# Weaving the down tiles of one block of tokens into the gate and up tiles of the next

**Trace summary.** One profiled execution on the slowest core, in us unless ns is written; L12 is line 12 of the kernel. 1 busy time (PEld: TensorE's weight loads), 2 busy tenths in 40 slices (PEclk: granted clock), 3 DMA queues, 4 the chain that ended last, 5 costly groups with the idle time before them and its releaser, 6 DMA issues.

```text
span 2292.2 us, 34118 instructions
## 1 busy us (share of the span) xinstructions
PE 2207.0 (96%) x11074; PEld 1266.3 (55%) x11075; DVE 791.6 (35%) x1723; ACT 372.1 (16%) x850; POOL 362.0 (16%) x2322
## 2 busy tenths in 40 slices
PE   6999999999999999999999999999999899999987
PEld 3464458888644688998888533333333233333323
DVE  1133655555571435874115322121112112111212
ACT  3222212111000322220224211000001000000001
POOL 0000020000001000000000033343333233333332
PEclk9999999999999999999999999999999999999999
DMA  9721242222485706558851499899899989989997
GB/s 380 257 73 57 90 149 92 87 79 88 162 254 175 255 3 204 173 165 291 269 186 68 184 411 422 353 422 422 361 419 422 421 358 422 422 356 422 422 422 301
DMA packets 196207, 602.77 MB, mean 263 GB/s; under 512 B 11042, under 2 KB 128034, under 8 KB 146850
## 3 DMA queue, kind: packets, MB, share of 16 engines
q1 hardware_dynamic: 193296, 598.64, 68.2%
q10 hardware_dynamic: 2834, 3.06, 0.4%
HBM read 600.62 MB, written 1.05 MB: 262 GB/s over the span
## 4 chain that ended last, share of the span: by engine, by line
PE 80%; DMA 11%; SPq 4%; DVE 2%; ACT 1%; issue 1%; POOL 0%; ACTq 0%; DVEq 0%; POOLq 0%
PE bank L372 52%; PE bank L929 27%; DMA wring<-in_w_gu 10%; SPq L2309 4%; DMA wring<-in_ev_w_in 1%; ACT big L1158 1%; DVE wring L1584 1%; PE bank L1018 1%; DVE hT L1584 0%; ACT tmp L1158 0%; PE bank L1011 0%; PE bank L680 0%; DVE big L1590 0%; POOL hT L2272 0%; PE bank L474 0%
## 5 line engine op out<-in xcount | busy, mean ns | idle before, releaser
L929 PE MATMUL bank<-wring,big 128*64 128x512 f32 x3456 | 773.4, 596 | 42.2 <-DMA wring<-in_w_gu 33.2
L929 PEld LDWEIGHTS bank<-wring,big 128*64 128x64 f32 x3456 | 234.9, 137 | 530.2 <-issue 410.0
L372 PE MATMUL bank<-hT,wring 128*128 128x256 f32 (+2 forms) x1888 | 452.9, 394 | 5.6 <-ACT hT L1158 3.0
L372 PEld LDWEIGHTS bank<-hT,wring 128*128 128x128 f32 x1888 | 321.6, 192 | 119.6 <-issue 88.8
L372 PE MATMUL bank<-big,wring 128*128 128x256 f32 (+1 forms) x1096 | 341.8, 473 | 0.0
L2295 POOL COPY big<-hT 128x8 f32 x2240 | 312.9, 201 | 108.8 <-issue 108.8
L372 PEld LDWEIGHTS bank<-big,wring 128*128 128x128 f32 x1096 | 207.5, 190 | 130.3 <-issue 114.0
L372 PE MATMUL bank<-wring 128*128 128x256 f32 (+1 forms) x1408 | 246.0, 328 | 2.0 <-DVE wring L1584 1.9
L372 PEld LDWEIGHTS bank<-wring 128*128 128x128 f32 x1408 | 216.0, 191 | 21.4 <-DVE wring L1584 2.6
L1158 ACT ACTIVATE big<-bank 128x256 f32<-128x256 f32 (+3 forms) x240 | 89.9, 390 | 753.3 <-PE bank L1011 385.1
L1587 DVE TENSOR_SCALAR big<-bank 128x512 f32<-128x512 f32 (+1 forms) x74 | 50.2, 678 | 446.5 <-PE bank L929 445.0
(11 more groups left out here) (169 smaller groups left out, 1222.1 us busy)
## 6 DMA issues: line engine op xcount, KB each, us to landing
wring<-in_w_gu SPq DMA_DIRECT2D x256, 1024.0 KB, 19.0
wring<-in_w_down SPq DMA_DIRECT2D x128, 1024.0 KB, 18.8
wring<-in_ffn_w_up SPq DMA_DIRECT2D x44, 1024.0 KB, 5.1
wring<-in_mod_w SPq DMA_DIRECT2D x24, 1024.0 KB, 14.9
wring<-in_mod_w SPq DMA_DIRECT2D x48, 512.0 KB, 4.5
wring<-in_ffn_w_down SPq DMA_DIRECT2D x16, 1024.0 KB, 5.3
wring<-in_w_ada SPq DMA_DIRECT2D x16, 1024.0 KB, 5.2
wring<-in_w_in SPq DMA_DIRECT2D x14, 1024.0 KB, 11.9
```

Source lines behind the costliest of these rows:

```text
L372: ins = pe.matmul(o, l, r, start=start, stop=stop, skip_group_check=True)
L929: ins = pe.matmul(o, l, r, start=start, stop=stop, skip_group_check=True)
```

**Old kernel.**

| what | value |
|---|---|
| time, median of 3 runs | 2289.09 us (2288.22 to 2292.54) |
| span of the profiled execution | 2292.2 us |
| TensorE busy | 2207.0 us (96%) |
| matmuls with expert tiles, `bank<-wring,big` 128x512 | 3456, 773.4 us (36 blocks of 96) |
| chain that ended last | TensorE 80%, DMA 11%, SyncE's queue 4% |
| loads of `in_w_gu` and `in_w_down` | 256 and 128 of 1024 KB |
| HBM read | 600.62 MB |

**Reference program.**

```python
def moe_ffn(h, w_router, b_router, w_gu, b_gu, w_down, b_down):
    ...
    top_val, top_idx = lax.top_k(logits, TOP_K)
    gates = jax.nn.softmax(top_val, axis=-1)
    ...
    def expert_block(args):
        xblk, e = args
        hg = xblk @ w_gu[e] + b_gu[e]
        x_glu, x_lin = hg[:, :D_FF], hg[:, D_FF:]
        x_glu = jnp.minimum(x_glu, SWIGLU_LIMIT)
        x_lin = jnp.clip(x_lin, -SWIGLU_LIMIT, SWIGLU_LIMIT)
        act = x_glu * jax.nn.sigmoid(SWIGLU_ALPHA * x_glu) * (x_lin + 1.0)
        return act @ w_down[e] + b_down[e]
    yb = lax.map(expert_block, (xb, blk_e))
    y = yb.reshape(P, D) * gate_pad[:, None]
    out = jnp.zeros((T + 1, D), y.dtype).at[tok_pad].add(y)[:T]
```

**Patch.** TensorE no longer does d0 to d3 at the end of a block. It does them in the next turn of the loop, in the order g0, d0, g1, d1, g2, d2, g3, d3, g4, g5, g6, g7 (d of the block before, g of this one); after the last block the four d tiles stand alone. The first block counts `moe_used` as if d tiles stood in it. SyncE's order of loads stays, but it waits for each place by the new order: the d places of an expert are free only in the block after its last one. The transposes of the activations end the turn, the flip of the gates stands behind g4, and VectorE takes the result of the down product after the selections.

```diff
+        WOVEN = [("g", 0), ("d", 0), ("g", 1), ("d", 1), ("g", 2), ("d", 2), ("g", 3), ("d", 3),
+                 ("g", 4), ("g", 5), ("g", 6), ("g", 7)]
+        FREED_BY = {tile: n + 1 for n, tile in enumerate(WOVEN)}
...
             with pe.Fori(1, nblk) as b:
+                last_e = pe.value_load(itab[0:1, 1, bass.ds(b - 1, 1)], min_val=0, max_val=NE - 1)
                 e = pe.value_load(itab[0:1, 1, bass.ds(b, 1)], min_val=0, max_val=NE - 1)
 
                 pe.wait_ge(G("m_xg"), b + 1)
-                gate_up(range(2), e, G("moe_used"))
-                pe.wait_ge(G("m_gs"), b)
-                flip(bank[7], SGS.rearrange("p t s -> p (t s)"), 2, G("m_gt"))
-                gate_up(range(2, 8), e)
+                for n, (kind, t) in enumerate(WOVEN):
+                    if kind == "d":
+                        down(t, last_e, b)
+                    else:
+                        gate_up(t, e, G("moe_used") if n and WOVEN[n - 1] == ("d", 3) else None)
+                    if (kind, t) == ("g", 4):
+                        pe.wait_ge(G("m_gs"), b)
+                        flip(bank[7], SGS.rearrange("p t s -> p (t s)"), 2, G("m_gt"))
...
                 turn_act(1)
-                down(e, b + 1)
             pe.wait_ge(G("m_xg"), nblk + 1)
+            pe.wait_ge(G("m_ac"), nblk * 2)
+            for t in range(4):
+                down(t, NE - 1, None)
...
-                take_y(b)
                 gselect(ep, b - 1, b)
                 dve.wait_ge(G("m_rows"), b + 2)
                 select(es, b + 2)
+                take_y(b)
...
+            def used(s, last_block):
+
+                if s < GUC:
+                    sp.wait_ge(G("moe_used"), last_block * RING + FREED_BY["g", s])
+                else:
+                    sp.wait_ge(G("moe_used"), last_block * RING + (RING + FREED_BY["d", s - GUC]))
...
-                    sp.wait_ge(G("moe_used"), done * RING + (s + 1))
+                    used(s, done)
```

More of the change, by code:

```diff
@@ L1027, in token_ids, with gate_up, down @@
                         G("m_rows") if tt else inc)
[L1029 to L1054, removed]
+            def gate_up(t, e, first=None, second=None):
+                ws = wslot(t, e)
+                for q in range(4):
+                    inc = (first, second, None, G("moe_used"))[q]
+                    if t == 7 and q % 2:
+                        inc = G("m_glu") if q == 1 else G("m_lin")
+                    xmm(halves(bank[4 + q // 2], q % 2), kchunk(XG, t), ws[:, T2 * q:T2 * q + T2], False, t == 7, inc)
+            def down(s, e, n):
+                if n is not None and s < 2:
+                    pe.wait_ge(G("m_ac"), (n - 1) * 2 + (s + 1))
+                ws = wslot(GUC + s, e).rearrange("p (j n) -> p j n", j=2)
+                for j in range(2):
+                    k = 2 * s + j
+                    for i in range(2):
+                        last = j == 1 and i == 1
+                        xmm(halves(bank[6], i), kchunk(AC, k), ws[:, j, T2 * i:T2 * i + T2], k == 0, k == 7,
+                            (G("m_y") if s == 3 else G("moe_used")) if last else None)
             def scatter(inc=None, halfway=None):
@@ L1073, in _, with gate_up_first @@
             pe.wait_ge(G("m_xg"), 1)
-            gate_up(range(1), 0)
+            first_block = [WOVEN.index(("g", t)) - (WOVEN.index(("g", t - 1)) if t else -1) for t in range(8)]
+            def gate_up_first(t):
+                gate_up(t, 0, None, G("moe_used") if first_block[t] == 2 else None)
+            gate_up_first(0)
             pe.wait_ge(G("routed"), 1)
@@ L1077, in _ @@
             mm(bk[:, 0:ROUTE], ones[0:NE, :], routed, True, True, fl)
-            gate_up(range(1, 8), 0)
+            for t in range(1, 8):
+                gate_up_first(t)
             pe.wait_ge(G("gates"), 1)
@@ L1099, in _ @@
             pe.wait_ge(G("m_xg"), 2)
-            turn_act(1)
+            token_ids(3, None)
             pe.wait_ge(G("m_lin_in"), 1)
@@ L1103, in _ @@
             bias()
-            down(0, 1, range(2))
-            token_ids(3, None)
-            down(0, 1, range(2, 4))
+            pe.wait_ge(G("m_tok"), 1)
+            turn_act(1)
             with pe.Fori(1, nblk) as b:
+                last_e = pe.value_load(itab[0:1, 1, bass.ds(b - 1, 1)], min_val=0, max_val=NE - 1)
                 e = pe.value_load(itab[0:1, 1, bass.ds(b, 1)], min_val=0, max_val=NE - 1)
                 pe.wait_ge(G("m_xg"), b + 1)
-                gate_up(range(2), e, G("moe_used"))
-                pe.wait_ge(G("m_gs"), b)
-                flip(bank[7], SGS.rearrange("p t s -> p (t s)"), 2, G("m_gt"))
-                gate_up(range(2, 8), e)
+                for n, (kind, t) in enumerate(WOVEN):
[6 more added lines that the diff above has]
+                        flip(bank[7], SGS.rearrange("p t s -> p (t s)"), 2, G("m_gt"))
                 pe.wait_ge(G("m_sgt"), b)
```

**After the run.** New time over old: 1.0166, so slower.

The changed kernel takes 2329.32 us (2328.22 to 2331.47, 4 runs) against 2290.53 us of the kernel before on the same chip: a ratio of 1.0166, 95% interval 1.0151 to 1.0180. It is 38.8 us slower.

The account below looks back on a forecast made before the run. The prediction took the expert stage to be bound by its loads. Four holes, each losing 12.4 us instead of 8.7, add 15 us, the start 4 us and the end about 1 us: 2309 us, range 2295 to 2323 us.

Parts of the forecast that it names:

- the sign: Whole kernel: slower was given a chance of 0.77, within 0.2% 0.10, and faster 0.13.
- The expert stage is bound by its loads: Expert stage: loads run at 422 GB/s when nothing holds them, 29.8 us an expert against TensorE's block of 25.51 us.
- the loss comes from when places come free: Two-block experts: bytes do not fall; the d places come free only in the third block, d3 at 65.0 us.
- 12.4 us lost instead of 8.7: Each of four two-block experts: next expert but one has g0 at about 72 us, against 59.6; 15 us in all.
- by 27.3 us: Two-block expert: loads fill the ring by then, counted from zero where its g0 lands and TensorE starts its first block.
- The estimated 2 us from a freed place to flowing data: Loads after a freed place: seen 0.4 us later, then an estimated 2 us until data flow.
- TensorE saves the 0.23 us before d0 in each block: TensorE, each block: 0.23 us before d0 saved, but TensorE waits for loads anyway.
- The start of the stage: First expert: its d places also come free later, an estimated 4 us.
- The end: After the last load: about 1 us more of TensorE's work remains.
- The way to a faster kernel that the prediction took for the strongest: Hole before second block closes to 2.5 us, later releases cost nothing: four times 6 us saved, 2265 us; faster 0.13.

**Why the prediction missed, though it had the sign.**

The main cause of the measured outcome, 38.8 us slower: the four down tiles (d0 to d3) of an expert are now used in the next block, so their places in the ring of weights come free later, and after an expert with two blocks the loads stand still for it, since the d loads stand in SyncE's list ahead of gate and up loads whose places are free. These four holes in the loads grew from 35.7 to 65.7 us, by 30.0 us, of which the rows put down about 6 us (4 x 1.5, below) to a granted clock that fell in the first block of such an expert. Runs with other orders show the cause. With the four d tiles ahead of g0 in the same rebuilt loop the holes were 36.1 us and the kernel took 2294.16 us against 2292.63 us before (no difference). With the d tiles right behind g0 the holes were 47.4 us and the time 22.4 us over the kernel before. With the d tiles between g3 and g4, where the first d place comes free later still, the holes were 75.9 us and the time 54.1 us over it. And with every expert cut to one block (tokens beyond the 64th left out), before and after, the change cost 9.5 us instead of 38.8.

The forecast was a loss of 20 us: 15 in the holes, 4 at the start of the stage and 1 at its end. The spans of the two profiled executions differ by 37.4 us: 30.0 in the holes, 5.2 at the start and 4.0 at the end, less 1.8 us by which the stage began earlier. Point by point:

- "The expert stage is bound by its loads" held: 422 GB/s in every order outside the holes and the two ends of the stage, and with one block for each expert TensorE was busy 90.0 of 100 us before and after, at the same pace.
- That the loss comes from when places come free, above all from the d places in the third block (the block behind the two of such an expert), held, and so did the sign.
- The step that failed is the size of the hole, the load time lost at each two-block expert: "12.4 us lost instead of 8.7". The 8.7 was nearly right (35.7 / 4 is 8.9), but the new hole is 16.4 us on average, so the change costs four times 7.5 us and not four times 3.7. The prediction's sum took TensorE's block at the 25.51 us of before. The first block of the four two-block experts took 28.8, 27.5, 27.3 and 25.9 us instead, an average of 27.4, and every later release moves with it. Windows of the first and the last of these blocks, and of the second block of the first expert:

```profile
1439.75:1468.55 28.80, 28.19 (x131) 9.92 (x131) 3.91 (x8) 2.19 (x5) 5.52 (x42) 0.90 0.91 378
2027.06:2052.97 25.91, 25.28 (x131) 9.34 (x131) 3.92 (x8) 2.19 (x5) 7.31 (x56) 1.00 1.01 422
1468.55:1494.42 25.87, 25.28 (x131) 9.50 (x131) 5.28 (x14) 2.19 (x5) 9.09 (x67) 1.00 0.81 298
```

The whole block of 25.9 us ran at a granted clock of 1.00; the one of 28.8 us ran at 0.90 on average. The holes follow: 18.1 us where the first block took 28.8, 16.7 for 27.5, 16.1 for 27.3, and 14.8 for 25.9. So the fallen clock takes on average (27.4 - 25.9) = 1.5 us of each hole; no run held the clock by itself. The blocks at full clock are 0.4 us longer than reckoned, twice in a hole, 0.8 us.

Two smaller terms make up the rest of the 4.0 us by which the 12.4 was short. The last d load left 15.0 us after the third block's start (1509.4 less 1494.42), where the sum has 14.4 (8 tiles of 1.75 and 0.4): 0.6 us. And the ring was full sooner than "by 27.3 us", as these windows around the end of the first block show, at the first and at the last of the four experts:

```profile
1465.00:1470.00 5.00, 4.39 (x32) 2.15 (x30) 2.84 (x9) 0.72 (x3) 2.46 (x17) 1.00 0.11 46
1470.00:1475.00 5.00, 5.00 (x26) 1.66 (x24) 0.09 (x1) 0.00 (x0) 3.89 (x30) 1.00 0.59 210
```

```profile
2052.00:2054.00 2.00, 1.37 (x9) 0.62 (x10) 1.09 (x5) 0.66 (x2) 1.86 (x13) 1.00 0.67 279
2054.00:2056.00 2.00, 2.00 (x12) 0.62 (x10) 0.50 (x3) 0.00 (x0) 1.59 (x12) 1.00 0.00 0
```

At 422 GB/s the loads ended at about 1465.5 us (46 / 422 x 5) and 2053.3 us (279 / 422 x 2), that is 25.8 and 26.3 us after the first block began, 1.0 to 1.5 us sooner. With the 1.5, 0.8 and 0.6 us this comes to about the 4.0. The estimated 2 us from a freed place to flowing data, which the sum did not take from rows, is not what was short: the load issued at 1470.66 us had data flowing by 1472.5 at the latest, since the 5 us from 1470 hold 2.5 us of load time (210 / 422 x 5).

- "TensorE saves the 0.23 us before d0 in each block" did not come true. The loop now turns behind the transposes, and there TensorE stands still for 0.6 us in the blocks that no load holds up (8.9 / 15), as this view of the changed kernel's waits (us in total, times, longest) shows:

```profile
PE bank L933 <- DMA wring<-in_w_gu: 64.6, 21, 4.6
...
PE bank L933 <- issue: 8.9, 15, 0.7
```

It cost little: with the four d tiles first in the same loop TensorE also stands still at the turn (0.71 us), and that kernel is level with the kernel before.
- The start of the stage, where the first expert's d places come free late, was reckoned at 4 us and shows about 5.2 us. The end was reckoned at 1 us and shows 4.0 us, 22.9 less 18.9 us from the last load to the end of the span. Neither size came from a row.
- The way to a faster kernel that the prediction took for the strongest, that the hole before the second block closes to 2.5 us and the later releases cost nothing, came half true. At the last two-block expert, at full clock, the loads stood still before the second block from about 2053.3 to 2056 us, 2.7 us; at the first, where the clock had fallen, from about 1465.5 us until after the load issued at 1470.66 us. But the later releases did cost: at the last expert, too, the hole is 14.8 us in all.

**What to carry to other kernels.**

A ring that is loaded in one order and used in another lets go of its places late, and a single list of loads with waits lets one late place hold up all that stand behind it. When work is delayed or woven in, write down at which tile each place comes free, first and last of a group, and set that against the list of loads. Look for the cost where the ring is full, here after the four experts whose tiles are used twice (holes of 8.9 us before and 16.4 us after), not in the steady stretch, where the late releases did not show (422 GB/s before and after).

**What the runs showed of the hardware.**

The granted clock fell in one order and not in the other at the same busy time. With one block for each expert TensorE was busy 90.0 of 100 us in both orders, but the kernel before waited for loads 163 times, at most 0.6 us, at a clock of 1.00, and the changed one 29 times, up to 5.6 us, at 0.95. In the full changed kernel, windows of 4 us around the end of one wait of 4.6 us (the first block begins at 1439.75 us):

```profile
1438.00:1442.00 4.00, 2.25 (x6) 0.77 (x8) 0.00 (x0) 0.00 (x0) 3.29 (x26) 0.60 1.01 422
1442.00:1446.00 4.00, 4.00 (x12) 1.09 (x10) 0.00 (x0) 0.00 (x0) 2.96 (x23) 0.54 1.00 418
1446.00:1450.00 4.00, 4.00 (x20) 1.26 (x18) 0.00 (x0) 0.00 (x0) 0.00 (x0) 1.00 1.02 426
```

Behind the wait the clock is 0.54, near 1.2 of 2.4 GHz for nearly the whole window, and then back at 1.00. The length of the wait alone does not tell: in the same kernel the clock also fell behind a wait of 1.84 us (72 matmuls from 1380.05 us took 17.37 us, the clock being 0.50 from 1382 to 1384 us), and it did not fall behind one of 2.85 us (as many from 1409.88 us took 15.67 us at 1.00). The Trainium skill's page "TensorE: Matmul & The Clock Gate" (section "Part 1: The HAM clock gate") has these two levels, the lower one for an idle engine; the rows agree. With one block for each expert, where the loads set the pace (422 GB/s in both orders), this cost nothing; in the first block of a two-block expert the holes were longer with it, up to 18.1 us against 14.8.
